# Low part of the attention weight tiles: subtraction moved from GpSimd to VectorE

## The edit

The subtraction `w_low` is taken out of GpSimd's list and put into VectorE's: in each step t behind the rotation of tile t (where the tile is K or Q), and ahead of all the small items of step t, VectorE makes `wlo` of tile t+2. The count on `wlo_ready` that stands for the first two tiles is now given by VectorE.

```diff
         @block.vector
         def _(dve):
+            dve.sem_inc(wlo_ready, PAIR)
             dve.wait_ge(consts_in, 64)
+
+            def w_low(g, t):
+                r = t % PAIR
+                dve.wait_ge(whi_ready, TILES * g + t + 1)
+                dve.tensor_tensor(wlo[:, r], w[:, r], whi[:, r].bitcast(F32), ALU.subtract).then_inc(wlo_ready, 1)
...
                     if h is not None and attn_kind(t)[0] in "KQ":
                         dve.wait_ge(proj_ready, TILES * h + t + 1)
                         rotate(h, t)
+                    if h is not None:
+                        nxt = t + PAIR
+                        w_low(h + nxt // TILES, nxt % TILES)
                     for item, g in st.items(t):
...
         @block.gpsimd
         def _(pool):
-            def w_low(g, t):
-                r = t % PAIR
-                pool.wait_ge(whi_ready, TILES * g + t + 1)
-                pool.tensor_tensor(wlo[:, r], w[:, r], whi[:, r].bitcast(F32), ALU.subtract).then_inc(wlo_ready, 1)
-
-            pool.sem_inc(wlo_ready, PAIR)
             def stage(st):
                 g = st.head
                 for t in range(TILES if g is not None else 0):
-                    nxt = t + PAIR
-                    w_low(g + nxt // TILES, nxt % TILES)
                     what = attn_kind(t)
```

## What the kernel has to compute

```
def attn_project(u, w_in, pos):
    parts = split_sizes(u @ w_in, ATTN_SPLITS)          # u: (tokens, 1024), w_in: (1024, 11264)
    qs = [rope(p..., pos) for p in parts[0:3]]
    ks = [rope(p..., pos) for p in parts[3:6]]
    vs = [p... for p in parts[6:9]]
    return qs, ks, vs, parts[9]                         # parts[9]: the gate
...
o, lse = banded_attention(q, k, v, blk)                 # for each window
y = merge_groups(outs, lses)                            # weights: softmax over the windows' lse
return (y * silu(gate)) @ w_out
```

## The kernel as it stood

| | us |
|---|---|
| median of three runs | 1597.28 (1592.59 to 1598.26) |
| the profiled execution's own time | 1597.77 |
| its span in the trace | 1595.9 |
| TensorE matmul busy | 1392.7 (87%) |
| VectorE busy | 797.8 (50%) |
| ScalarE busy | 664.9 (42%) |
| GpSimd busy | 429.4 (27%) |

### Its profile

How to read it: one execution, slowest core, us unless ns; L and a number is a source line. 1 busy time by engine, 2 the same in 40 slices (tenths; PEclk the granted TensorE clock), 3 DMA queues, 4 the chain that set the end, 5 groups by cost and what they waited for, 6 DMA issues and landing times. The chain is left out here.

```text
span 1595.9 us, 29912 instructions
## 1 busy us (share of the span) xinstructions
PE 1392.7 (87%) x11218; PEld 1322.1 (83%) x11218; DVE 797.8 (50%) x1405; ACT 664.9 (42%) x1434; POOL 429.4 (27%) x384
## 2 busy tenths in 40 slices
PE   4999989998999989999678985898897888873896
PEld 4999889997999979999567985887787778762896
DVE  4444385433754437443434226546847748564323
ACT  3333433334334334433424334464554654732332
POOL 2545233451335523454100110003113113130011
PEclk8999999999999999999878996999999999986898
DMA  4652244422454324543219205341633534423811
GB/s 151 186 166 84 78 125 149 146 81 79 126 161 136 87 72 125 161 147 101 73 53 308 81 0 151 94 121 40 197 108 107 158 104 139 137 67 130 244 53 56
DMA packets 269059, 190.66 MB, mean 119 GB/s; under 512 B 10544, under 2 KB 253952, under 8 KB 268544
## 3 DMA queue, kind: packets, MB, share of 16 engines
q1 hardware_dynamic: 268928, 188.86, 39.5%
HBM read 159.92 MB, written 49.75 MB: 131 GB/s over the span
## 5 line engine op out<-in xcount | busy, mean ns | idle before, releaser
L1306 POOL TENSOR_TENSOR wlo<-w,whi 128x1024 fp32r<-128x1024 f32 x88 | 214.0, 2433 | 425.8 <-ACT whi L1001 425.8
L845 PE MATMUL at_proj<-uhi,whi 128*128 128x272 f32 x1408 | 310.5, 302 | 10.0 <-issue 5.9
L845 PE MATMUL at_proj<-uhi,wlo 128*128 128x272 f32 x1408 | 293.1, 290 | 0.0
L845 PE MATMUL at_proj<-ulo,whi 128*128 128x272 f32 x1408 | 292.8, 290 | 0.0
L845 PEld LDWEIGHTS at_proj<-uhi,whi 128*128 128x128 f32 x1408 | 221.2, 191 | 14.4 <-issue 7.3
L845 PEld LDWEIGHTS at_proj<-ulo,whi 128*128 128x128 f32 x1408 | 223.5, 190 | 0.0
L845 PEld LDWEIGHTS at_proj<-uhi,wlo 128*128 128x128 f32 x1408 | 222.3, 191 | 0.0
L1001 ACT ACTIVATE whi<-w 128x1024 fp32r<-128x1024 f32 x88 | 93.1, 1058 | 288.3 <-PE at_proj L845 270.7
L1724 PE MATMUL sd_proj<-uhi,sd_whi 128*128 128x272 f32 x640 | 148.1, 314 | 16.3 <-DVE sd_wlo L2113 16.3
L341 PE MATMUL m_acc<-m_yhi,m_whi 128*128 128x272 f32 x512 | 111.9, 301 | 41.4 <-DVE m_ylo L474 38.0
L1724 PE MATMUL sd_proj<-ulo,sd_whi 128*128 128x272 f32 x640 | 136.2, 296 | 0.0
(11 more groups left out here) (289 smaller groups left out, 2535.9 us busy)
## 6 DMA issues: line engine op xcount, KB each, us to landing
w<-in_attn_w_in_dram SPq DMA_DIRECT2D x92, 512.0 KB, 4.0
sd_w<-in_ssd_w_in_dram SPq DMA_DIRECT2D x40, 512.0 KB, 4.2
m_rows<-mixed SPq DMA_DIRECT2D x32, 272.0 KB, 5.5
sd_h<-in_state_ssm_dram SPq DMA_DIRECT2D x16, 512.0 KB, 6.1
sd_bc<-acs_p SPq DMA_DIRECT2D x16, 512.0 KB, 5.5
out_s_ssm_dram<-sd_h SPq DMA_DIRECT2D x16, 512.0 KB, 6.1
m_w<-in_attn_w_out_dram SPq DMA_DIRECT2D x7, 1024.0 KB, 5.9
m_w<-in_ssd_w_out_dram SPq DMA_DIRECT2D x7, 1024.0 KB, 5.7
```

Of the source, the lines that this page charges most:

```text
L845: last = pe.matmul(proj[:, r, h, 0:HALF], a[:, r, kk * P:(kk + 1) * P], b[:, kk, h * HALF:(h + 1) * HALF], start=(kk == 0 and a is whi and ...
L1306: pool.tensor_tensor(wlo[:, r], w[:, r], whi[:, r].bitcast(F32), ALU.subtract).then_inc(wlo_ready, 1)
```

## Timing with the edit

New time over old: 1.0307, so slower.

| | before | after |
|---|---|---|
| median of four runs, us | 1597.24 (1592.59 to 1598.26) | 1645.26 (1642.35 to 1648.54) |
| ratio to before | | 1.0307, 95% interval 1.0275 to 1.0339 |
| span of the profiled execution, us | 1595.9 | 1641.0 |
| VectorE busy, us | 797.8 (50%) | 925.0 (56%) |
| GpSimd busy, us | 429.4 (27%) | 266.1 (16%) |

The kernel became 3.1% slower, 48 us at the median. From the page after: the first lines, and the moved subtraction among the costliest groups (columns: line, engine, operation, shapes, count, then busy us and mean ns, then the idle time before it and what ended it).

What follows compares the result with a forecast made beforehand. The prediction took TensorE to bound the attention phase and summed 2.5 + 2.9 + 2.9 - 2 + 2.6 to about +9 us (+6 without the clock). It forecast 1605 us, range 1599 to 1610.

Steps and rivals of the forecast that it cites:

- One more subtraction of about 1.25 us on VectorE, which is half idle, costs nothing inside a group: Inside a group of the attention phase: the added VectorE subtraction of about 1.25 us was claimed to cost nothing.
- 6.5 us of waits for VectorE and GpSimd: TensorE's waits ended by VectorE or GpSimd, 25 to 795 us, claimed to lie only where one group gives way to another.
- The low part of the next group's tile 1 comes behind the window merge, so its projection starts about 3.5 us later: Changes of group: projection 3.5 us later, the turn of the merge's result 2.9; the first loses about 2.5, the third 2.9.
- With GpSimd quiet the merge is faster and gives back 2 us at the end of the last group: Group's end with no projection behind it: the window merge, no longer slowed by GpSimd, was to give back about 2 us.
- A longer idle spell leaves the second and third change a restart at the low clock, 1.3 us each: Second and third change of group: TensorE was to restart briefly at the low clock, an estimated 1.3 us each.

## Looking back

### Why the prediction was wrong

The prediction was 1605 us, 8 us slower; the kernel became 48 us slower. The main cause: VectorE works through its list in order, and at three steps of each group the moved subtraction and work that TensorE needs at once stand one behind the other there. The largest part, 25 of the 48 us, is step 19, where the subtraction also waits for a load and for ScalarE while that work stands behind it. With only the subtractions of steps 2, 19 and 21 (12 of 88) put back on GpSimd the kernel took 1597.91 us, that of before (ratio 1.0009, 0.9987 to 1.0031), although VectorE kept the other 76.

- **One more subtraction of about 1.25 us on VectorE, which is half idle, costs nothing inside a group.** This is the step that failed: the cost was put at nothing inside a group. It priced the instruction, not what it waits for and what stands behind it. At step 19 of every group VectorE stood idle for 6.6 to 7.1 us in front of the subtraction, while two mask additions that would have freed a PSUM bank waited behind it; TensorE waited 4.6 to 5.0 us instead of about 0.5, four times, and then ran for about six microseconds at half its clock. That is 25 of the 48 us in the two traces. With only these four subtractions on VectorE and the other 84 on GpSimd, the kernel took 1614.44 us, 18 more than before; with them moved behind the items of their step in the changed kernel, it took 1628.94, 16 less than the changed one. The profile before showed the warning: VectorE's mask additions of the sample scores started as soon as TensorE had filled each bank, and TensorE waited just 0.5 us behind them, so any delay there was a delay of TensorE. The prediction's 6.5 us of waits for VectorE and GpSimd, "all where one group gives way to the next", left these out: the same view has four of them, one in each group, 2.0 us in all.
- **The low part of the next group's tile 1 comes behind the window merge, so its projection starts about 3.5 us later.** Right in mechanism and about right in size. TensorE waited 8.0, 3.8 and 3.5 us for that low part. To the start of the third tile's rotation the three changes of group cost 2.6, 4.8 and 4.7 us (12.1), where the prediction had 2.5, 4.2 and 4.2 with its estimate for the clock (10.9). With the low parts of step 21, four of them, back on GpSimd the kernel took 1623.81 us, 21 less than the changed one, the end of the last group included.
- **At step 2 a second wait inside a group was missed.** The subtraction goes ahead of the gating of the sample tokens, whose buffer TensorE needs: 1.92 us of wait, three times, in the changed kernel and none with steps 2, 19 and 21 on GpSimd. Here the subtraction waits for no load; it took 2.21 us instead of 1.25, beside an addition of GpSimd. The places cost 6.1 us in the traces, and no run moved them alone.
- **With GpSimd quiet the merge is faster and gives back 2 us at the end of the last group.** The merge did become faster: its first addition of denominators fell from 2.74 to 0.68 us, and TensorE's wait for the merge there from 7.17 to 5.13, the 2 us forecast. But behind it came a new wait of 8.30 us: SyncE issues the load of the value cache only after a weight load that waits for the low part of step 21, even though no tile follows the last group. That end lost 5.0 us instead of gaining 2. The prediction followed the low part to TensorE only, and not to the other engine that counts it.
- **A longer idle spell leaves the second and third change a restart at the low clock, 1.3 us each.** The prediction gave no row for this; at these two places it came out about right, and the larger part was missed. At the second and third change one more stretch at granted 0.50 each (from 424.9 and 633.2 us on) lost 1.4 and 1.5 us. But the four stretches at 0.50 behind the waits of step 19 lost 11.6 us, of the 14.0 by which the loss to the lower level rose (12.9 to 26.9); idle time rose by 35.9 us. The clock is the less exact part of any such sum: with the wait of step 19 taken away, 14.2 us of idle time went, but only 2.8 us of the clock's loss, since stretches at the lower level appeared behind other waits. What decides whether a given short wait is followed by one stays open.

Away from these places the reasoning held: with 76 subtractions on VectorE, projections waited for one of them only twice, 2.8 us in all, both times some 20 us behind a change of group, and the kernel took the time of before.

### What to carry to other kernels

An operation moved to an idle engine brings its own waits into that engine's list; ask, for each place it lands, what it waits for, what stands behind it, and who waits for that, and look also at places where the profile before shows a wait near zero, for such a place can be tight and not free. In a list worked in order, preparation for a later tile is better placed behind the work that frees buffers for the current one; at step 19 this alone brought back 16 us. A semaphore that counts the moved operation may be read by a third engine, such as the one that issues loads in order, and its whole list moves with it.

### What the runs showed of the hardware

The subtraction took 1.23 us on VectorE alone (39 of 88) and 2.21 to 2.32 us right behind a rotation (46; three more took 1.9), where GpSimd starts to add the rotated halves at the same time; GpSimd's small addition of 128x32 took 1.23 instead of 0.25 us there. Timelines of GpSimd and VectorE after, and GpSimd's small addition before:

```profile
241.37 1.27 POOL L1336 TENSOR_TENSOR at_q<-at_straight,at_crossed 128x512 f32<-128x512 f32 x1 [19.66 <-DVE at_crossed L1143]
242.60 1.23 POOL L1340 TENSOR_TENSOR at_qs<-at_straight,at_crossed 128x32 f32<-128x32 f32 x1
...
241.51 2.21 DVE L1133 TENSOR_TENSOR wlo<-w,whi 128x1024 fp32r<-128x1024 f32 x1 [0.23 <-DVE at_crossed L1143]
```

```profile
40.88 0.25 POOL L1339 TENSOR_TENSOR at_ks<-at_straight,at_crossed 128x32 f32<-128x32 f32 x1
```

GpSimd's first addition keeps its length (1.27 us, before 1.29) and ends at 242.64, and the subtraction ends 1.08 us later; the small addition ends just behind the subtraction (243.83 against 243.72). They run one after the other, not side by side at half speed. The merge shows the same: beside GpSimd's subtraction an addition of two SBUF operands took 2.74 instead of 0.68 us, while the reciprocal, with one operand, took 3.34 us in both traces, though at the second change GpSimd's next subtraction ran beside it from 404.86 to its end at 405.99. The Trainium skill ("SBUF — State Buffer", SBUF: two separate sides) says that a VectorE operation with two SBUF inputs and a GpSimd operation that reads SBUF exclude each other for the whole instruction; the trace agrees, with these numbers. So the mean of the moved operation was 1.80 us and not the 1.25 us that the prediction took from the Mamba phase.
